# Rotated queries loaded 32 rows at a time, and the single heads' softmax denominators inverted as 128x4 by way of DMA and DRAM

**Trace summary.** One profiled execution on the slowest core, in us unless ns is written; L12 is line 12 of the kernel. 1 busy time (PEld: TensorE's weight loads), 2 busy tenths in 40 slices (PEclk: granted clock), 3 DMA queues, 4 the chain that ended last, 5 costly groups with the idle time before them and its releaser, 6 DMA issues.

```text
span 3557.1 us, 44788 instructions; the slowest of 8 cores (3530.0 to 3557.1 us)
## 1 busy us (share of the span) xinstructions
PE 3409.7 (96%) x15752; PEld 1480.5 (42%) x15752; DVE 1366.5 (38%) x1840; ACT 1045.1 (29%) x1543; POOL 442.3 (12%) x643
## 2 busy tenths in 40 slices
PE   5899998989999999899999999999999999999997
PEld 2344443333333345344444444444434444444443
DVE  3476533777777831332233320001233333331003
ACT  4500114878787842500000000003340000000001
POOL 1033320111111110200000000000110000000000
PEclk9999999999999999999999999999999999999999
DMA  9345543765577476554444466766565555556444
GB/s 153 51 101 109 107 130 96 118 83 125 83 131 107 82 194 142 152 97 76 79 73 82 71 137 122 139 114 142 107 172 107 107 107 108 100 108 148 75 79 118
DMA packets 293374, 393.93 MB, mean 111 GB/s; under 512 B 176931, under 2 KB 204579, under 8 KB 292388
## 3 DMA queue, kind: packets, MB, share of 16 engines
q0 software_dynamic: 73520, 233.40, 37.5%
q1 hardware_dynamic: 219638, 157.67, 17.9%
HBM read 474.35 MB, written 78.14 MB: 155 GB/s over the span
## 4 chain that ended last, share of the span: by engine, by line
PE 73%; DMA 4%; ACT 3%; DVE 2%; issue 1%; POOL 0%; ACTq 0%; DVEq 0%; POOLq 0%; SPq 0%
PE psA L1477 17%; PE psB L1455 9%; PE psA L1462 9%; PE psB L1462 9%; PE psA L1455 9%; PE psA L1410 6%; DMA arena<-arena 3%; PE psB L890 3%; PE psA L854 2%; PE psB L868 2%; PE psA L840 2%; PE psA L857 2%; PE psA L1384 1%; PE psB L879 1%; PE psA L1337 1%
## 5 line engine op out<-in xcount | busy, mean ns | idle before, releaser
L1477 PE MATMUL psA<-arena 128*128 128x512 bf16 x2816 | 617.7, 379 | 0.0
L1097 POOL DMA_DIRECT2D arena<-wst x328 | 175.9, 540 | 1977.5 <-PE psA L1477 535.5
L1477 PEld LDWEIGHTS psA<-arena 128*128 128x128 bf16 x2816 | 275.5, 98 | 332.1
L1462 PE MATMUL psB<-arena 128*128 128x512 bf16 x1408 | 318.3, 379 | 0.0
L1455 PE MATMUL psA<-arena 128*128 128x512 bf16 x1408 | 318.3, 379 | 0.0
L1462 PE MATMUL psA<-arena 128*128 128x512 bf16 x1408 | 318.3, 379 | 0.0
L1455 PE MATMUL psB<-arena 128*128 128x512 bf16 x1408 | 318.2, 379 | 0.0
L959 ACT ACTIVATE arena<-psA 128x1024 bf16<-128x1024 f32 x256 | 262.2, 1024 | 56.2 <-PE psA L857 52.1
L954 ACT ACTIVATE arena<-psA 128x1024 bf16<-128x1024 f32 x256 | 261.6, 1022 | 55.2 <-DMA arena<-arena 29.8
L1698 DVE TENSOR_TENSOR arena<-psA,arena 128x512 f32<-128x512 f32 x64 | 44.3, 691 | 560.2 <-PE psA L1477 560.2
L1410 PE MATMUL psA<-arena 128*128 128x512 bf16 x1024 | 231.1, 379 | 2.5 <-DMA arena<-s_mix 2.5
(11 more groups left out here) (165 smaller groups left out, 3629.0 us busy)
## 6 DMA issues: line engine op xcount, KB each, us to landing
arena<-wst POOLq DMA_DIRECT2D x296, 512.0 KB, 6.4
arena<-s_x SPq DMA_DIRECT2D x48, 512.0 KB, 8.3
arena<-pst POOLq DMA_DIRECT2D x36, 512.0 KB, 7.7
arena<-xt SPq DMA_DIRECT2D x32, 512.0 KB, 6.9
s_x<-arena SPq DMA_DIRECT2D x64, 256.0 KB, 2.9
arena<-wst POOLq DMA_DIRECT2D x32, 384.0 KB, 6.1
arena<-xp POOLq DMA_DIRECT2D x16, 512.0 KB, 52.4
s_qkd<-arena SPq DMA_DIRECT2D x64, 128.0 KB, 2.5
```

The costliest lines, as they stand in the source:

```text
L1097: e.dma_start(out=ring_place(k, i)[:, 0:n, :], in_=k.wst[k.stream.block(name), :, 0:n, :]).then_inc(k.w_ld[i % RING], 16)
L1462: m = e.matmul(out=bank(b + 1), lhsT=place(("u", p, f))[:, c, :], rhs=H[:, c, tsl(t)], start=c == 0, stop=c == 15)
L1477: m = e.matmul(out=bank(i % 4), lhsT=place(("d", p, n, f // 16))[:, f % 16, :], rhs=act(f)[:, tsl(t)], start=f == 0, stop=f == NFC - 1)
```

**Timings so far.**

- median of 3 runs: 3577.03 us (3563.13 to 4141.36)
- the profiled execution: 3558.88 us, its span 3557.1 us
- spans of the 8 cores: 3530.0 to 3557.1 us, granted clock 0.988 to 0.992
- busy over the span: PE 96%, DVE 38%, ACT 29%, POOL 12%
- chain that ended last: PE 73%, DMA 4%, ACT 3%, DVE 2%

**Computes.**

```python
def mla_attention(q_nope, q_rope, k_nope, k_rope, v):          # 8 heads, 128 + 64 wide, v 128 wide
    scale = (MLA_NOPE_DIM + MLA_ROPE_DIM) ** -0.5
    ...
        s = (jnp.einsum('bqhd,bkhd->bhqk', qn_b, k_nope)
             + jnp.einsum('bqhr,bkr->bhqk', qr_b, k_rope))
        p = jax.nn.softmax(s.astype(jnp.float32) * scale, axis=-1).astype(v.dtype)
        return jnp.einsum('bhqk,bkhd->bqhd', p, v)

def diff_attention(q1, q2, k1, k2, v, lam):                    # 4 pairs of heads, 128 wide, v 256 wide
    ...
        p = (p1 - lam * p2).astype(v.dtype)
        return jnp.einsum('bhqk,bkhe->bqhe', p, v)
...
    x = x + concat([out_mla, out_diff]) @ w_out                # S = 2048, D = 2048
    x = x + CrossAttn(RMSNorm(x), RMSNorm(mem))
    x = x + SwiGLU(RMSNorm(x))
    return rms_norm(x, g_final)
```

**Patch.** The 64 rows of a head's rotated queries, held twice on the 128 partitions, were loaded in two transfers of 64 rows, and are loaded in four of 32 rows; the same for the rotated key. The denominators of the first 30 of the 32 blocks of the single heads no longer go through a reciprocal of 128x512. SyncE's queue copies row 0 of the copied denominators to a 128x4 tile, VectorE inverts that tile three groups later (`invert`), SyncE stores it to a DRAM row of 512 numbers, waits for the store, and loads the row to all 128 partitions. `finish_m` of these blocks comes four groups later than before, at the place just ahead of `take_m`, and their stores to DRAM are moved likewise. The last two blocks keep the old way.

```diff
--- before.py
+++ after.py
@@ -666,6 +666,7 @@
 
 
 SCALE_D, SCALE_M = 128.0 ** -0.5, 192.0 ** -0.5
+FAR = 30
 SHARE = (3, 1, 5, 1, 1, 4, 0, 0, 4, 2, 5, 0, 1, 3, 1, 1)
 
 
@@ -692,16 +693,16 @@
         e.dma_start(out=dst, in_=src).then_inc(k.d_ld[h % 2], 16)
 
 
-def load_single(k, e, h, parts=range(5)):
+def load_single(k, e, h, parts=range(7)):
 
     qm, qr, km, vm = job_places(k)[1]
     for x in parts:
         if x == 0:
             dst, src = qm[h % 2], k.QN[h]
-        elif x < 3:
-            r0 = 64 * (x - 1)
-            dst, src = qr[h % 2][r0:r0 + 64, :], k.QR[h // 2].rearrange("(s x p) t -> x s p t", s=2, x=2)[h % 2]
-        elif x == 3:
+        elif x < 5:
+            r0 = 32 * (x - 1)
+            dst, src = qr[h % 2][r0:r0 + 32, :], k.QR[h // 2].rearrange("(s x p) t -> x s p t", s=2, x=2)[h % 2][(x - 1) % 2]
+        elif x == 5:
             dst, src = km[h % 2], k.KN[h]
         else:
             dst, src = vm[h % 2], k.Vm[h]
@@ -710,8 +711,8 @@
 
 def load_key(k, e):
     kr = job_places(k)[2]
-    for r0 in (0, 64):
-        e.dma_start(out=kr[r0:r0 + 64, :], in_=k.KR.rearrange("(s x p) t -> x s p t", s=2, x=2)[0]).then_inc(k.kr_ld, 16)
+    for i in range(4):
+        e.dma_start(out=kr[32 * i:32 * i + 32, :], in_=k.KR.rearrange("(s x p) t -> x s p t", s=2, x=2)[0][i % 2]).then_inc(k.kr_ld, 16)
 
 
 def stage_attention(k, nc):
@@ -740,6 +741,8 @@
     acc, den, rec = k.tiny[:, 0:12].rearrange("p (a b) -> p a b", a=3), k.tiny[:, 12:16].rearrange("p (a b) -> p a b", a=2), k.tiny[:, 16:20].rearrange("p (a b) -> p a b", a=2)
     bank, sm = k.bank, k.sm
     d_ld, m_ld, kr_ld = k.d_ld, k.m_ld, k.kr_ld
+    dq, rq = k.colx[:, 8:12], k.colx[:, 12:16]
+    dq_ld, rq_ok, s_rq, dn_ld = (k.sem(n) for n in ("dq_ld", "rq_ok", "s_rq", "dn_ld"))
     s_od, s_om = k.keep("s_od", 4), k.keep("s_om", 4)
     te = k.sem("te", 4)
     sc_d, ex_d, nd, pv_d, ev_d, sqe, ssum, lne, rse, fin_d = (k.sem(n) for n in ("sc_d", "ex_d", "nd", "pv_d", "ev_d", "sqe", "ssum", "lne", "rse", "fin_d"))
@@ -780,7 +783,7 @@
             m, kp = at(g)
             if j == 6 and s >= 2:
                 square(s - 2)
-            if s % 2 == 0 and 3 <= j < 8 and s // 2 + 1 < 8:
+            if s % 2 == 0 and 3 <= j < 10 and s // 2 + 1 < 8:
                 if j == 3 and s:
                     e.wait_ge(pv_m, 16 * s)
                 load_single(k, e, s // 2 + 1, [j - 3])
@@ -790,7 +793,9 @@
                 load_pair(k, e, s // 4 + 1, [j - 8])
             if 11 <= s < 15 and j % 8 == 1:
                 feed(k, e, 2 * (s - 11) + j // 8)
-            if kp == 7 and m:
+            if kp == 3 and 2 <= m < FAR + 2:
+                store_m(m - 2)
+            if kp == 7 and m > FAR:
                 store_m(m - 1)
             if j == 14 and s >= 2:
                 store_d(s - 2)
@@ -820,6 +825,17 @@
             if s >= 2:
                 e.wait_ge(pv_d, s - 1)
             e.dma_start_transpose(out=DT[s % 2][:, :, i * 128:(i + 1) * 128], in_=E[2 * (T % 3)]).then_inc(te[T % 4], 16)
+            m = (T - 1) // 2
+            if T % 2 and m < FAR:
+                e.wait_ge(ev_m, m + 1)
+                if m:
+                    e.wait_ge(rq_ok, m)
+                e.dma_start(out=dq, in_=dn[0:1, :].rearrange("o (p c) -> o p c", c=4)).then_inc(dq_ld, 16)
+            if T % 2 == 0 and 0 < T <= 2 * FAR:
+                e.wait_ge(rq_ok, m + 1)
+                e.dma_start(out=k.RQ.rearrange("o (p c) -> (o p) c", c=4), in_=rq).then_inc(s_rq, 16)
+                e.wait_ge(s_rq, 16 * (m + 1))
+                e.dma_start(out=dn, in_=k.RQ.partition_broadcast(128)).then_inc(dn_ld, 16)
         for T in range(4 * NS - 4, 4 * NS):
             e.wait_ge(*turned(T))
         e.wait_ge(pv_m, 256)
@@ -844,9 +860,9 @@
             m_, kp = at(g)
             h, q0 = m_ // 4, (m_ % 4) * 512
             if g % 32 == 0:
-                e.wait_ge(m_ld[h % 2], 80 * (h // 2 + 1))
+                e.wait_ge(m_ld[h % 2], 112 * (h // 2 + 1))
                 if g == 0:
-                    e.wait_ge(kr_ld, 32)
+                    e.wait_ge(kr_ld, 64)
             if g:
                 e.wait_ge(ex_m, g)
             ks = [slice((2 * kp + b) * 128, (2 * kp + b + 1) * 128) for b in range(2)]
@@ -1001,9 +1017,19 @@
             e.tensor_copy(out=dn, in_=bank(7))
             e.tensor_copy(out=mo, in_=bank(6)).then_inc(ev_m, 1)
 
+        def invert(m_):
+
+            e.wait_ge(dq_ld, 16 * (m_ + 1))
+            if m_:
+                e.wait_ge(s_rq, 16 * m_)
+            e.reciprocal(out=rq, in_=dq).then_inc(rq_ok, 1)
+
         def finish_m(m_):
             e.wait_ge(ev_m, m_ + 1)
-            own(e.reciprocal(out=dn, in_=dn))
+            if m_ < FAR:
+                e.wait_ge(dn_ld, 16 * (m_ + 1))
+            else:
+                own(e.reciprocal(out=dn, in_=dn))
             if m_ >= 2:
                 e.wait_ge(s_om[(m_ - 2) % 4], 16 * ((m_ - 2) // 4 + 1))
             e.tensor_tensor(out=ogm[m_ % 2], in0=mo, in1=dn, op=ALU.mult).then_inc(fin_m, 1)
@@ -1023,6 +1049,8 @@
             if j % 4 == 0 and g:
                 normalise(g // 4 - 1)
             if kp == 2 and m_:
+                if 2 <= m_ < FAR + 2:
+                    finish_m(m_ - 2)
                 take_m(m_ - 1)
             if kp in (2, 4, 6):
                 pair_sum(m_, kp // 2 - 1)
@@ -1030,7 +1058,9 @@
                 take_d(s - 2)
             if j == 13 and s >= 2:
                 finish_d(s - 2)
-            if kp == 6 and m_:
+            if kp == 5 and 0 < m_ <= FAR:
+                invert(m_ - 1)
+            if kp == 6 and m_ > FAR:
                 finish_m(m_ - 1)
         pair_sum(31, 3)
         normalise(4 * NS - 1)
@@ -1766,6 +1796,7 @@
     k.X2 = dscr("s_x2", [2, 16, 128, HALF], F32)
     k.X3 = dscr("s_x3", [16, 128, HALF], F32)
     k.RS3 = dscr("s_rs3", [1, HALF], F32)
+    k.RQ = dscr("s_rq", [1, 512], F32)
     with contextlib.ExitStack() as es:
         def sb(name, shape, dt):
             return es.enter_context(nc.sbuf_tensor(name, list(shape), dt))
```

**After the run.** Change in run time: +0.55%.

The changed kernel takes 3582.68 us (median; 3571.94 to 3961.94) against 3572.40 us for the kernel before, measured beside it. The ratio is 1.0055, 95% interval 1.0034 to 1.0077: slower by 0.55%, where faster was forecast. In some executions, of the kernel before too, the cores of a die ran some per cent longer at a lower granted clock, and the ratios leave these executions out. The profiled execution has cores of 3546.0 to 3599.1 us.

The account below looks back on a forecast made before the run. TensorE was taken to set the pace. Of 28 us of waits and 6 us of clock, two thirds, 23 us, were counted, plus 5 us from earlier transposes: 3577 - 28 = 3549 us, range 3518 to 3595 us.

Parts of the forecast that it names:

- That the loads hold up the transposes, and that smaller ones cure it: Attention stage, single heads' loads: 32-row transfers keep transposes at pace; 28 us waits, 6 us clock, two thirds counted, plus 5 us.
- The reason given for the cure: Loads of rotated queries, 16.0 us for 256 KB: 32-row transfers would be spread better, so the transposes keep their pace.
- That the three small transfers land before VectorE needs them: Each block's inversion: at 2.1 us each they land in time, groups being about 2.5 us; VectorE waits if one is late.
- That the 128x512 reciprocals are off the path: VectorE, 30 of 3.34 us, about 100 us: off the path, except where a late transpose follows, worth a few us.
- That the small transfers' traffic costs nothing: Three small transfers per block queue with the transposes; the forecast's sum holds no loss for them.
- The way to end slower: Transposes crawl beside loads, small transfers behind them, VectorE's waits hold up buffers and banks: 1 us per 30 blocks, 3607 us.

**Why the prediction was wrong.**

The main cause: with the inversion by DMA, VectorE, which works in order, stands in front of small transfers that land late, and TensorE and ScalarE stop behind it. With the same transfers in the same queue but nobody waiting for their results the kernel took 0.9898 of the time before; with the waits it takes 1.0055. That is 1.6% for the waits, and with 0.35% for the transfers themselves more than the 1.4% that the faster loads give. Most of it came with the wait for the last of the three transfers, the broadcast: with VectorE waiting for the first one alone, the four cores without a long fall of the clock took 3527.6 to 3531.4 us, against 3512.6 to 3529.7 us without waits and 3546.0 to 3599.1 us with both.

**That the loads hold up the transposes, and that smaller ones cure it: right, and worth more than forecast.** This term of the sum was 28 us, made of waits for transposes, some clock, and earlier transposes. With the new loads alone the kernel ran at 0.9863 (0.9844 to 0.9883) of the time before, about 49 us. The attention stage on core 3 went from 669.3 to 626.4 us, and the mean granted clock of the eight cores from about 0.989 to 0.993. The direct waits of TensorE for transposes, 28.0 us on that core, were not the whole price. One window with such a load did 157 matmuls where an undisturbed one did 201, worth 9.6 us, at a granted clock of 0.92; and there are six such loads within the stage, seven with the one at its start. The 42.9 us that the stage became shorter are 6 to 7 us for each.

**The reason given for the cure: not borne out.** The forecast said that 32-row transfers would be spread better. With four transfers of 64 rows by half the columns, the same 128 KB each, the kernel ran at 0.9893, and the transposes landed after 15.2 us at most on core 3, from 26.1. What helps is mostly that there are four smaller transfers, which GpSimd also issues in two pairs some 13 us apart. The Trainium skill's page "DMA: Bandwidth & Descriptors", section "Why a DMA increments its semaphore by 16 and not by 1", lets a copy use the largest number of engines up to 16 that divides the slowest dimension of both sides, which for a source in two blocks of 32 rows would be two. The trace agrees as far as it shows the two-block transfers slower, 7.0 us against 4.2 us for 128 KB. The latest transpose beside the slower ones landed after 15.2 us, against 12.1 us, so the two blocks alone are not what cost the time; whether they did together with 256 KB in one transfer was not tried.

**That the three small transfers land before VectorE needs them: this is the step that failed.** For each block of 512 queries these are a copy of 2 KB out of the denominators, a store of 2 KB with their inverse, and a broadcast of it to all partitions. The forecast priced each at 2.1 us, the median landing of a 128 KB store before the change, named the danger of a late one, and put the loss at nothing in its sum. On core 3 of the changed kernel the medians are 3.3, 2.8 and 4.6 us, and the copy's longest is 19.5 us. Two more things were left out. The transfers depend on each other and SyncE issues them between transposes: in one block on core 1 it took 14.3 us from the inverse to the multiplication that waits for the broadcast. And a late one doesn't only delay its own use. `take_m`, which frees the two PSUM banks, and the pair sums, from which TensorE makes the denominators and which free ScalarE's tiles, stand behind it in VectorE's order. So VectorE's 45.8 us for broadcasts and 39.6 us for copies on core 1 became 37.7 us and 25.2 us of TensorE's idle time, with a lower clock behind the long ones: 0.81 over the 44 us around one wait of 15.4 us. With the wait for the copy alone the kernel ran at 0.9987 (0.9944 to 1.0029), but in its profiled execution half of the cores had, for some 160 us each, a granted clock of 0.81 that no run explains, worth some 25 us. By the waits themselves the shares are plainer: TensorE stood behind VectorE for 13.8 us in the mean of the eight cores with the wait for the copy alone, and for 41.7 us with both, and in the mean the other four cores took 8 us longer than the cores of the kernel without waits, where those of the changed kernel took 44 us longer. So both waits cost, and the larger part came when the wait for the broadcast was added; a kernel with that wait alone was not run. The place of the multiplication ahead of the bank copies is not the cause: with it there and no waits, four cores had spans of 3514.0 to 3536.5 us, against 3517.6 to 3529.7 us with it at its old place.

The Trainium skill's page "DMA: Bandwidth & Descriptors", section "Anatomy of one DMA — SWDGE (gpsimd) path", puts the fixed cost of a transfer on GpSimd's path at about 2 us, most of it the confirmation that the last byte has landed, whatever the size. The shortest landings here, on SyncE's queue, are of that order: 1.9 us for the copy of 2 KB, 2.0 us for the store, 3.1 us for the broadcast of 256 KB.

**That the 128x512 reciprocals are off the path: right.** They were 3.34 us each, some 100 us of VectorE's time. With the new loads and the reciprocals in place, TensorE was busy 43.44 of 44 us in the windows with loads as well. Taking them away had nothing to give.

**That the small transfers' traffic costs nothing: nearly right.** With the transfers in place and nobody waiting the kernel ran at 0.9898 of the time before, with the new loads alone at 0.9863: 0.35%, with the median landing of the transposes at 5.8 us instead of 4.4 on core 3.

**The way to end slower was named and priced too low.** It had the small transfers crawl behind late transposes beside the loads, at 1 us a block and 3607 us in all, as an alternative to the gain of the loads. In fact both happened: the loads' gain of 1.4% came, and about 2% (1.0055 / 0.9863 = 1.0195) went on the other side, some 2.3 us for each of 30 blocks. The longest stalls stood beside other loads, those of the pairs of heads: 3 MB from 799 us on, with a copy of 19.5 us behind them.

What also stays open is why transposes and small transfers still crawl beside the pairs' loads in the changed kernel, up to 30.1 us on core 3, while with the new loads alone none took over 12.1 us on that core. The broadcasts of 256 KB are among the new traffic there, but the same traffic without waits had a longest landing of 16.7 us.

**What to carry to other kernels.**

Before work is moved from an engine with time to spare to a chain of small DMAs, follow the engine's order behind the point where it will wait for the result. If anything that frees a buffer for the critical engine stands behind that wait, price the chain by its slowest case, as dependent transfers interleaved with what their queue already issues, not by the landing of one transfer in a quiet stretch. And try the parts of a change by themselves: here one part was worth 1.4% and the other hid it. Before a ratio is read as the price of a wait, look at the granted clock of every core: here a fall of the clock on half of them made the first wait look like the larger one.

**What the runs showed of the hardware.**

- A DMA of 2 KB took 19.5 us to land while transposes and 3 MB of loads were in flight, ten times its shortest, 1.9 us.
- A DMA transpose held SyncE's queue for 2.0 us in the median and for up to 18.0 us to issue on core 3, so that whatever follows it in the queue also starts late.
- Two transfers of 256 KB issued within 1.4 us made transposes land after up to 26.1 us; the same bytes as four of 128 KB kept them at 15.2 us (64 rows each) or 12.1 us (32 rows each) on the same core.
- After a pause of 15.4 us, matmuls of 128x512 took about twice their time for some 5 us; the granted clock was 0.81 over the 44 us around it, one part of the window at 1.2 GHz and the rest at 2.4 GHz.
- In the kernel with the wait for the copy alone, the granted clock was 0.81 on cores 4 and 5 for some 160 us and, 160 us after it had recovered, on cores 6 and 7, while TensorE was busy nearly all the time; a pair of 128x512 matmuls took 0.70 us there, 0.59 us elsewhere.
